# Reordering the head groups of a gated delta block: who turns heads, who decays, and where projection and convolution pieces are put

## The chip, the cores and the metric

The program runs on one core of a Trainium2 chip. The metric is the device time of one execution in microseconds (us). Three runs of the kernel before took 3005.72, 3003.19 and 3003.97 us; the median is 3003.97. Each core has TensorE (PE), VectorE (DVE), ScalarE (ACT), GpSimd (POOL) and SyncE (SP), which issues the DMAs. Each engine takes its instructions in program order; semaphores hold one engine until another has done its part.

## The reference

A first block on 512 tokens of 1024 channels (and 256 tokens of context), then two transformer layers. The change touches only the first block, and there the gated delta rule of eight heads, forwards and backwards:

```python
qkv = jax.nn.silu(_short_conv(qkv, conv_w))          # 5 taps along the tokens
q, k = _l2_norm(q), _l2_norm(k)
o_f, s_f = _gated_delta_rule(q, k, v, g[0], beta[0], s0_f)
...
decay = jnp.exp(jnp.where(incl, g[..., :, None] - g[..., None, :], -jnp.inf))
a_mat = jnp.where(strict, jnp.einsum('bhncd,bhnsd->bhncs', kb, k) * decay, 0.0)
sol = lax.linalg.triangular_solve(eye + a_mat, rhs, left_side=True, lower=True, unit_diagonal=True)
...
def step(state, inp):
    v_new = u_i - jnp.einsum('bhcd,bhdv->bhcv', w_i, state)
    o_i = (jnp.einsum('bhcd,bhdv->bhcv', q_i, state) + jnp.einsum('bhcs,bhsv->bhcv', qk_i, v_new))
    state = state * jnp.exp(gl_i)[..., None, None] + jnp.einsum('bhcd,bhcv->bhdv', k_i, v_new)
    return state, o_i
```

For each chunk of tokens a matrix of decayed key products is built and its unit triangular system inverted; then a scan carries the state from chunk to chunk. Everything is float32.

## The kernel before

The eight heads are taken two at a time, in four groups (G = 0 to 3). Tokens and context are six tiles of 128; a tile is also the chunk of the delta rule here. With two heads and two directions there are four matrices per tile. The order of every engine's work is written out by hand, one function per engine: pe_group, act_group, dve_group, pool_group, sp_group. A group has four stretches.

**Tile loop** (t = 0 to 5). PE: `rows(t)` writes the argument of the decay into bank 4 (the only bank for it; it waits for dec_ready of tile t-1), `turn_heads(t)` transposes keys, queries and values into banks 3 and 7, `products(t)` multiplies keys with keys and queries into banks 5 and 6. ACT: `decays(t)` takes four exponentials from bank 4; `squares(t)` squares the turned heads and copies keys and values out (it waits for tk_ready and tv_ready, which `turn_heads(t)` raises). DVE: `norms(t)`, `scores(t)` and `system(t)` build the system matrix `bt[t]`. SP writes the 32x32 blocks of each system to DRAM.

**The small inverse.** SP loads the diagonal blocks back as 48 rows, DVE inverts 16x16 blocks there step by step (`invert`), SP writes them out and loads them into the tile `inverse` (the e of the code), for which PE waits before `turn_inverse(0)`.

**Level steps** (i = 0 to 17). Three levels of six tiles merge the small inverses: `turn_inverse(i)` on PE, `turned(i)` on ACT, `product(i)` on PE, `product(i)` on ACT, `correction(i)` on PE, and a subtraction on DVE. Steps 0 to 5 are the first level, 6 to 11 the inner one, 12 to 17 the last. The scan's first tiles begin inside (`renew`, `grow`), and DVE copies the start state from the banks in `state_start`.

**Scan** (n = 1 to 5). Per step: `against` on PE (state with keys), `residual` on DVE, `renew` on PE, `renewed` on ACT, `grow` on PE, `new_state` on DVE, and for four steps `answer` and `inner`, summed by `out_sum`.

Between these, PE does the projection of the next group: `slab_parts` yields one unit after another, a unit being three matmuls of 512 columns (L149 to L151, split into high and low parts) or six of 256 for the context. A slab has eight units, and four more where it has context; the six slabs of a group are q, k, v, k, v, q with 64 units in all. `fills[G]` are the units of the next group; `take(fill, n)` does n of them in the tile loop, `take(fill, 99)` all the rest behind it, and `later` holds the first units of the group after that, done in the level steps and the scan. The weights of a slab come by DMA into `weights_raw`; ACT copies the high part (`split_hi`, L137), DVE subtracts it to get the low part (`split_lo`, L142), and PE waits for that (raw_read) before the slab's first unit. ACT takes a finished slab out of its bank (`act_raw`), starts its convolution with the center tap (`act_center`), DVE adds the other taps as pieces (`conv_ops`, taken one or more at a time with `take(conv, n)`), and ACT ends it with a silu (`act_head`). A table load (ACT_TABLE_LOAD) stands ahead of the first instruction on ACT whose function the loaded table lacks.

Behind the fourth group comes the tail (pe_tail, act_tail, dve_tail), where each head's output is scaled, turned and gated; `NORMED` says behind which slab a head is turned.

## Time and profile before

| | us |
|---|---|
| runs | 3005.72, 3003.19, 3003.97 |
| the profiled execution | 3005.72 |
| its span | 3004.1 |
| PE busy | 2901.5 |
| DVE busy | 2131.3 |
| ACT busy | 1395.2 |
| POOL busy | 456.1 |

The mean granted clock of TensorE over the span is 0.989. The span runs from the first to the last instruction; 1.6 us lie around it. The four groups take the stretch from about 122 to 595 us, so most of the span (the two layers) is not touched by the change. In a row of a timeline stand the start in us from the span's start, the time taken by all instructions of the row together, engine, line, operation, output and inputs, shape and count, and in brackets how long the engine sat idle before it and who released it.

### The profile page before, as it was taken

The page shows a single profiled execution, that of the slowest core. Times are in us where ns is not written, and L with a number is a line of the kernel's source. Part 1 is how long each engine was busy: PE and PEld are TensorE (multiplying, and loading weights), DVE is VectorE, ACT ScalarE, POOL GpSimd, SP SyncE. Part 2 cuts the span into 40 slices and gives each one's busy share as a digit, 9 for nine tenths or more (in the row PEclk, how much of TensorE's full clock was granted, in tenths as well). Part 3 has the DMA queues.
Part 4 walks back from the last instruction along what each step waited for, and adds up shares of the span by engine and source line. Part 5 has one row for each costly group of instructions (what it writes and reads, how often), then busy time and mean ns, then how long its engine had stood idle before and what let it go on. Part 6 is the DMA issues. An engine that isn't in the chain of part 4 may idle for free.

```text
span 3004.1 us, 50795 instructions
## 1 busy us (share of the span) xinstructions
PE 2901.5 (97%) x18548; PEld 2497.6 (83%) x18548; DVE 2131.3 (71%) x3193; ACT 1395.2 (46%) x2305; POOL 456.1 (15%) x356
## 2 busy tenths in 40 slices
PE   7999999899999999999999999899999999999998
PEld 3888888777799988777799988799888777899886
DVE  5677676355699845987799845899547886899535
ACT  3645555454366522334456522566323335566422
POOL 0113122184600011000300012100110000200012
PEclk9999999999999999999999999999999999999998
DMA  6212022123223322222322323233222322323322
GB/s 258 64 42 63 22 57 57 28 88 116 93 101 108 105 96 80 92 92 77 105 98 98 115 92 108 71 111 102 97 88 92 98 77 86 105 98 112 105 96 73
DMA packets 97245, 275.11 MB, mean 92 GB/s; under 512 B 35712, under 2 KB 36864, under 8 KB 95760
## 3 DMA queue, kind: packets, MB, share of 16 engines
q1 hardware_dynamic: 94016, 267.89, 27.3%
q10 hardware_dynamic: 2768, 4.25, 0.4%
q8 instruction: 93, 1.52, 0.2%
q0 software_dynamic: 320, 1.05, 0.1%
q14 instruction: 48, 0.39, 0.0%
HBM read 267.88 MB, written 5.28 MB: 91 GB/s over the span
## 4 chain that ended last, share of the span: by engine, by line
PE 83%; DVE 7%; ACT 3%; issue 2%; DMA 0%; ACTq 0%; DVEq 0%; POOL 0%; SPq 0%; POOLq 0%
PE bank L149 16%; PE bank L151 16%; PE bank L150 16%; PE bank L2053 8%; PE bank L2054 8%; PE bank L2055 8%; DVE weights_lo L142 1%; PE bank L1616 1%; DVE short_conv L1152 1%; ACT weights_hi L137 1%; PE bank L1679 1%; PE bank L2544 1%; PE bank L1630 1%; PE bank L2565 1%; PE bank L2555 1%
## 5 line engine op out<-in xcount | busy, mean ns | idle before, releaser
L142 DVE TENSOR_TENSOR weights_lo<-weights_raw,weights_hi 128x1024 fp32r<-128x1024 f32 (+2 forms) x258 | 397.5, 1541 | 323.2 <-ACT weights_hi L137 319.8
L137 ACT ACTIVATE weights_hi<-weights_raw 128x1024 fp32r<-128x1024 f32 (+2 forms) x250 | 285.3, 1141 | 433.3 <-PE bank L151 426.2
L149 PE MATMUL bank<-x_hi,weights_hi 128*128 128x512 f32 x832 | 336.3, 404 | 5.9 <-DVE x_lo L1943 4.2
L151 PE MATMUL bank<-x_hi,weights_lo 128*128 128x512 f32 x832 | 325.9, 392 | 0.0
L150 PE MATMUL bank<-x_lo,weights_hi 128*128 128x512 f32 x832 | 324.7, 390 | 0.0
L2053 PE MATMUL bank<-sum_hi,block_hi 128*128 128x256 f32 x960 | 270.7, 282 | 5.0 <-ACT bank L2205 3.7
L150 PE MATMUL bank<-hidden_lo,weights_hi 128*128 128x512 f32 x704 | 273.9, 389 | 0.0
L149 PE MATMUL bank<-hidden_hi,weights_hi 128*128 128x512 f32 x704 | 273.9, 389 | 0.0
L151 PE MATMUL bank<-hidden_hi,weights_lo 128*128 128x512 f32 x704 | 273.9, 389 | 0.0
L2054 PE MATMUL bank<-sum_lo,block_hi 128*128 128x256 f32 x960 | 270.2, 281 | 0.0
L2055 PE MATMUL bank<-sum_hi,block_lo 128*128 128x256 f32 x960 | 269.0, 280 | 0.0
L149 PE MATMUL bank<-normed_hi,weights_hi 128*128 128x512 f32 (+1 forms) x512 | 196.1, 383 | 8.0 <-ACT grid L1004 7.0
L2053 PE MATMUL bank<-x_hi,block_hi 128*128 128x256 f32 x640 | 181.5, 284 | 13.7 <-DVE block_lo L2357 7.7
L149 PEld LDWEIGHTS bank<-x_hi,weights_hi 128*128 128x128 f32 x832 | 156.9, 189 | 40.6 <-issue 4.8
L150 PE MATMUL bank<-normed_lo,weights_hi 128*128 128x512 f32 (+1 forms) x512 | 188.1, 367 | 0.0
L151 PE MATMUL bank<-normed_hi,weights_lo 128*128 128x512 f32 (+1 forms) x512 | 187.9, 367 | 0.0
L2053 PEld LDWEIGHTS bank<-sum_hi,block_hi 128*128 128x128 f32 x960 | 180.9, 188 | 6.5 <-ACT bank L2205 4.4
L151 PEld LDWEIGHTS bank<-x_hi,weights_lo 128*128 128x128 f32 x832 | 156.4, 188 | 33.9
L150 PEld LDWEIGHTS bank<-x_lo,weights_hi 128*128 128x128 f32 x832 | 156.9, 189 | 31.0 <-issue 1.7
L2055 PEld LDWEIGHTS bank<-sum_hi,block_lo 128*128 128x128 f32 x960 | 181.2, 189 | 0.0
L2054 PEld LDWEIGHTS bank<-sum_lo,block_hi 128*128 128x128 f32 x960 | 180.9, 188 | 0.0
L2053 PE MATMUL bank<-x_hi,plain_block_hi 128*128 128x256 f32 x640 | 179.8, 281 | 0.8 <-DVE plain_block_lo L2362 0.8
(436 smaller groups left out, 7328.0 us busy)
## 6 DMA issues: line engine op xcount, KB each, us to landing
...
```

The costliest lines, as they stand in the source:

```text
L137: nc.scalar.activation(K.wh[:, slot, 0:cols], K.raw[:, slot, 0:cols], ACT.Copy).then_inc(S.wh_ready, 1)
L142: nc.vector.tensor_tensor(K.wl[:, slot, 0:cols], K.raw[:, slot, 0:cols], K.wh[:, slot, 0:cols].bitcast(F32), ALU.subtract).then_inc(S.raw_ ...
L149: nc.tensor.matmul(out, K.wh[:, slot, a:b], xh, start=start, stop=False)
L150: nc.tensor.matmul(out, K.wh[:, slot, a:b], xl, start=False, stop=False)
L151: return nc.tensor.matmul(out, K.wl[:, slot, a:b], xh, start=False, stop=stop)
L1152: ins = nc.vector.scalar_tensor_tensor(out=acc[:, base + lo:base + hi], in0=K.hv[i][:, base + lo + k - 2:base + hi + k - 2], scalar=K.wk[: ...
L1616: last = nc.tensor.transpose(pb[turn_bank(i)][:, 128 * q:128 * q + 128], K.e[:, q, t, :], K.ident[:, :])
L1630: last = nc.tensor.matmul(pb[3 + i % 2][own, 64 * q:64 * q + 64], K.bl[t][own, q, :] if i < STEPS_FIRST else K.bt[t][own, q, own], K.dd[ow ...
L1679: last = nc.tensor.matmul(pb[scan_bank(n, d)][:, part(j)], K.e[:, c, t, :], K.rr[:, c, :] if n else K.vs[:, t, j, :], start=True, stop=True)
L2053: nc.tensor.matmul(out, hi[:, a], x[0][:, k, :], start=start and k == 0, stop=False, skip_group_check=True)
L2054: nc.tensor.matmul(out, hi[:, a], x[1][:, k, :], start=False, stop=False, skip_group_check=True)
L2055: last = nc.tensor.matmul(out, lo[:, a], x[0][:, k, :], start=False, stop=(k == 3), skip_group_check=True)
```

## The change

Nothing is computed otherwise; instructions are placed elsewhere.

- ACT, tile loop: `squares(0)` ahead of the loop; in it `squares(t+1)` ahead of `decays(t)`. The evacuation of the next group's first slab and the high part of slab 2 (`next_begun`) go from the scan to the start of the group; `act_raw` of slab 1 goes from behind the loop into it (t = 3).
- PE, tile loop: heads, rows and products of tile 0 ahead of the loop; in it the fill unit first, then `turn_heads(t+1)`, `rows(t+1)`, `products(t+1)`.
- DVE, tile loop: `norms` one tile ahead, the low part of slab 2 behind `norms(0)`, that of slab 3 behind `system(4)`.
- `later`: 20 units (before 16) in the first two groups, 16 (before 8) in the third, 16 as before in the fourth. One in each of steps 13 to 17 (before in 6 to 11, 16 and 17), three in each scan step while they last.
- Convolution pieces on DVE: 6 (before 8) behind the inversion, one per level step to step 5 and two from step 6, none left for the scan (before ten). `state_start` stands behind the last level step and its pieces (before behind step 16's subtraction).
- ACT, levels: a head is ended and the next one's center started in steps 2, 8 and 12 (before in 0/1, 12/13 and 16/17), the last two heads in scan steps 2 and 4.
- Tail: head 0 is turned behind entry 9 instead of 10.

```diff
--- before.py
+++ after.py
@@ -427,7 +427,7 @@
 
 SPLIT_AT = {11: 0, 13: 1, 15: 2, 17: 3, 20: 4, 22: 5, 24: 6, 26: 7}
 
-NORMED = {TAIL.index(("u", m)) + (1 if m else 2): m for m in range(8)}
+NORMED = {TAIL.index(("u", m)) + 1: m for m in range(8)}
 GATED = {TAIL.index(("w", n)): tuple(range(8 + 4 * n, 12 + 4 * n)) for n in range(2)}
 GATED.update({i: GATED.get(i, ()) + (m,) for i, m in NORMED.items()})
 GATE_ORDER = tuple(y for i, entry in LATE for y in GATED.get(i, ()))
@@ -825,14 +825,6 @@
         act_head(act, 0, 5)
         act_sum_rows(act)
 
-    def next_begun(act, G):
-
-        if G + 1 < GROUPS:
-            act_raw(act, G + 1, 0, True)
-        else:
-            act_gate(act, 0, True)
-        split_hi(act, DN_SLAB + 6 * G + 8, 0, 1024)
-
     def act_group(act, G):
         more = G + 1 < GROUPS
 
@@ -861,18 +853,26 @@
                 last = nc.scalar.activation(K.decs[t % 2][:, c, :], pb[4][:, 128 * c:128 * c + 128], ACT.Exp,
                                             bias=K.ncum[:, t, at:at + 1])
             last.then_inc(S.dec_ready, 1)
+        if more:
+            act_raw(act, G + 1, 0, True)
+        else:
+            act_gate(act, 0, True)
+            split_hi(act, s, 0, 1024)
+            act_gate(act, 1)
+        squares(0)
+        if more:
+            split_hi(act, s, 0, 1024)
+            act_center(act, G + 1, 0)
         if G == 0:
-            next_begun(act, 0)
             act.wait_ge(S.gate_step, GATE_STEPS)
         for t in range(TILES):
+            if t + 1 < TILES:
+                squares(t + 1)
             decays(t)
-            squares(t)
+            if t == 3 and more:
+                act_raw(act, G + 1, 1)
         if more:
-            act_raw(act, G + 1, 1)
-            act_center(act, G + 1, 0)
             act_center(act, G + 1, 1)
-        else:
-            act_gate(act, 1)
         act.wait_ge(S.dve_step, (NORM_STEPS + SMALL_STEPS) * G + 2 * TILES)
         nc.scalar.activation(K.knorm[:, :, :], K.ssq[:, :, 0:2], ACT.Sqrt).then_inc(S.knorm_ready, 1)
         act.wait_ge(S.bt_ready, TILES * G + TILES + CREDIT)
@@ -941,10 +941,10 @@
                 renewed(0, i - STEPS_INNER - 3)
             if i == 3:
                 split_hi(act, DN_SLAB + 6 * G + 13 if more else TAIL_SLAB + 9, 1, 1024)
-            if more and i in (0, 12, 16):
-                act_head(act, G + 1, {0: 1, 12: 2, 16: 3}[i])
-            if more and i in (1, 13, 17):
-                act_center(act, G + 1, {1: 3, 13: 4, 17: 5}[i])
+            if more and i in (2, 8, 12):
+                head = {2: 1, 8: 2, 12: 3}[i]
+                act_head(act, G + 1, head)
+                act_center(act, G + 1, head + 2)
         for n, (f, b, x) in enumerate(scan_steps()):
             if n == 0:
                 continue
@@ -952,11 +952,8 @@
             renewed(n, 1)
             if x is not None:
                 state_out(x, (f, b))
-            if more and n == 3:
-                act_head(act, G + 1, 4)
-            if more and n == 4:
-                next_begun(act, G + 1)
-                act_head(act, G + 1, 5)
+            if more and n in (2, 4):
+                act_head(act, G + 1, 3 + n // 2)
 
     def ctx_bank(G, i):
         return pb[2 + i % 2 if G == 0 else 2][:, 0:CTX]
@@ -1196,14 +1193,16 @@
                                                      in1=wide(pb[5 + t % 2][:, 128 * j:128 * j + 128], 1, 2),
                                                      op0=ALU.mult, op1=ALU.mult)
             ins.then_inc(S.bt_ready, 1)
-        if G == 0:
-            split_lo(dve, s, 0, 1024)
+        norms(0)
+        split_lo(dve, s, 0, 1024)
         for t in range(TILES):
-            norms(t)
+            if t + 1 < TILES:
+                norms(t + 1)
             if t < 4:
                 scores(t)
             system(t)
-        split_lo(dve, s + 1, 1, 1024)
+            if t == 4:
+                split_lo(dve, s + 1, 1, 1024)
         nc.vector.tensor_tensor(K.tail2[:, :, :].rearrange("p t (d j) -> p t d j", j=2),
                                 K.tail_s[:, :, :].rearrange("p t (d h) -> p t d h", h=HEADS)[:, :, :, 2 * G:2 * G + 2],
                                 wide(K.n2[:, :, :], 2, 2), ALU.mult).then_inc(S.tail_ready, 1)
@@ -1244,7 +1243,7 @@
         if more:
             split_lo(dve, s + 3, 1, 1024)
             split_lo(dve, s + 4, 0, 1024)
-            take(conv, 8)
+            take(conv, 6)
         else:
             split_lo(dve, s + 5, 1, 1024)
         def state_start():
@@ -1265,13 +1264,12 @@
                     x = K.e[own, 2 * d:2 * d + 2, t, other]
                     ins = nc.vector.tensor_tensor(x, x, pb[5 + i % 2][own, 0:128].rearrange("p (j v) -> p j v", v=64), ALU.subtract)
             ins.then_inc(S.e_ready, 1)
-            if i == STEPS_LEVEL - 2:
-                state_start()
-            take(conv, 1)
+            take(conv, 1 if i < STEPS_FIRST else 2)
             if i in (2, 5) and not more:
                 split_lo(dve, s + 6 + i // 5, i // 5, 1024)
             if i == 5 and more:
                 split_lo(dve, s + 5, 1, 1024)
+        state_start()
 
         def residual(n, tiles):
 
@@ -1318,9 +1316,6 @@
                 out_sum(*before)
             if n < 5:
                 new_state(n, (f, b))
-                take(conv, 3 if n < 3 else 2)
-            if n == 4 and more:
-                split_lo(dve, s + 6, 0, 1024)
             before = (x, (f, b)) if x is not None else None
         out_sum(*before)
         take(conv, 99)
@@ -1551,7 +1546,7 @@
 
     def pe_group(pe, G, fills):
         s, v = DN_SLAB + 6 * (G + 1), DN_EVIC + 6 * (G + 1)
-        fill, later = fills[G], islice(fills[G + 1], 16 if G + 2 < GROUPS else 8 if G + 1 < GROUPS else 16)
+        fill, later = fills[G], islice(fills[G + 1], 20 if G + 2 < GROUPS else 16)
         if G == 0:
             take(fill, 8)
             pe_sum_rows(pe)
@@ -1654,11 +1649,15 @@
                     last = nc.tensor.matmul(pb[5 + i % 2][own, 64 * j:64 * j + 64], K.pp[other, i % 2, 64 * j:64 * j + 64],
                                             K.e[other, 2 * d + j, TILE_ORDER[i % TILES], other], start=True, stop=True)
             last.then_inc(S.w_ready, 1)
+        turn_heads(0)
+        rows(0)
+        products(0)
         for t in range(TILES):
-            rows(t)
-            turn_heads(t)
-            products(t)
-            take(fill, 2 if G == 0 and t < 2 else 1)
+            take(fill, 1 if G else 2)
+            if t + 1 < TILES:
+                turn_heads(t + 1)
+                rows(t + 1)
+                products(t + 1)
         take(fill, 99)
         busy(pe, pb[turn_bank(0)], 8)
         for i in range(3):
@@ -1730,8 +1729,8 @@
                 if i == STEPS_INNER + 4:
                     pe.wait_ge(S.ks_ready, 2 * (G + 1))
                 grow(0, i - STEPS_INNER - 4, TILE_ORDER[i - STEPS_INNER - 4])
-            if i >= STEPS_FIRST:
-                take(later, 1 if i < 12 or i > 15 else 0)
+            if i > STEPS_INNER:
+                take(later, 1)
         correction(STEPS_LEVEL - 1)
         for n, (f, b, x) in enumerate(scan_steps()):
             if n == 0:
@@ -1739,10 +1738,9 @@
             tiles = (f, b)
             for d, t in enumerate(tiles):
                 against(n, d, t)
-            if x is None:
-                take(later, 1)
-            else:
+            if x is not None:
                 answer(n, x, tiles)
+            take(later, 1)
             if n == 1:
                 pe.wait_ge(S.e_ready, STEPS_LEVEL * (G + 1) + CREDIT)
             for d, t in enumerate(tiles):

PE in front of the second tile of the second group (line numbers of the kernel after are its own); `sum_rows` with `row_pairs` are the argument rows, `identity` with `keys_queries` and `head_v` the turned heads. Before:

```order
L149 MATMUL bank<-normed_hi,weights_hi 128x256
L150 MATMUL bank<-normed_lo,weights_hi 128x256
L151 MATMUL bank<-normed_hi,weights_lo 128x256
L149 MATMUL bank<-normed_hi,weights_hi 128x256
L150 MATMUL bank<-normed_lo,weights_hi 128x256
L151 MATMUL bank<-normed_hi,weights_lo 128x256
L1589 MATMUL bank<-sum_rows_140,row_pairs 128x128 x4
L1591 MATMUL bank<-not_included,identity_r 128x512
L1573 MATMUL bank<-identity,keys_queries_174 128x128 x4
L1578 MATMUL bank<-identity,head_v 128x128 x2
L1601 MATMUL bank<-keys_queries_174 128x128
L1603 MATMUL bank<-keys_queries_174 128x128
```

After:

```order
L149 MATMUL bank<-normed_hi,weights_hi 128x512
L150 MATMUL bank<-normed_lo,weights_hi 128x512
L151 MATMUL bank<-normed_hi,weights_lo 128x512
L1568 MATMUL bank<-identity,keys_queries_174 128x128 x4
L1573 MATMUL bank<-identity,head_v 128x128 x2
L1584 MATMUL bank<-sum_rows_140,row_pairs 128x128 x4
L1586 MATMUL bank<-not_included,identity_r 128x512
L1596 MATMUL bank<-keys_queries_174 128x128
```

The turned heads stand in front of the argument rows, and the fill unit (L149 to L151) in front of them stems from slab 2 (512 columns) where it was the context part of slab 1.

ACT at the start of the second group; `decay` are the exponentials, `square_junk`, `decayed_keys` and `values` the squares and copies. Before:

```order
L934 ACTIVATE state_out_182<-bank,minus_exp_sum 128x128 x4
L861 ACT_TABLE_LOAD
L861 ACTIVATE decay<-bank,log_beta_less_sum 128x128 x4
L847 ACTIVATE square_junk<-bank 128x512
L849 ACTIVATE decayed_keys<-bank 128x256
L852 ACTIVATE values<-bank 128x256
L861 ACTIVATE decay_odd<-bank,log_beta_less_sum 128x128 x4
L847 ACTIVATE square_junk<-bank 128x512
L849 ACTIVATE decayed_keys<-bank 128x256
L852 ACTIVATE values<-bank 128x256
```

After:

```order
L934 ACTIVATE state_out_182<-bank,minus_exp_sum 128x128 x4
L768 ACTIVATE head_q<-bank 128x512
L839 ACTIVATE square_junk<-bank 128x512
L841 ACTIVATE decayed_keys<-bank 128x256
L844 ACTIVATE values<-bank 128x256
L137 ACTIVATE weights_hi<-weights_raw 128x1024
L791 ACTIVATE short_conv_206<-head_q,short_taps 128x512
L839 ACTIVATE square_junk<-bank 128x512
L841 ACTIVATE decayed_keys<-bank 128x256
L844 ACTIVATE values<-bank 128x256
L853 ACT_TABLE_LOAD
L853 ACTIVATE decay<-bank,log_beta_less_sum 128x128 x4
```

The table load and the first exponentials stand behind the squares of two tiles, and each later group of exponentials behind the squares of the tile after.

DVE at the last level steps of the second group. Before:

```order
L1266 TENSOR_TENSOR inverse<-inverse,bank 64x2x64 x2
L1254 COPY state_192<-bank 128x256 x2
L1152 SCALAR_TENSOR_TENSOR short_conv_206<-head_v,short_taps,short_conv_206 128x510
L1266 TENSOR_TENSOR inverse<-inverse,bank 64x2x64 x2
L1152 SCALAR_TENSOR_TENSOR short_conv_206<-head_v,short_taps,short_conv_206 128x254
L1284 SCALAR_TENSOR_TENSOR residual<-bank,minus_exp_sum,values 128x128 x4
```

After:

```order
L1265 TENSOR_TENSOR inverse<-inverse,bank 64x2x64 x2
L1149 SCALAR_TENSOR_TENSOR short_conv_207<-head_q,short_taps,short_conv_207 128x510
L1149 SCALAR_TENSOR_TENSOR short_conv_207<-head_q,short_taps,short_conv_207 128x511
L1265 TENSOR_TENSOR inverse<-inverse,bank 64x2x64 x2
L1149 SCALAR_TENSOR_TENSOR short_conv_207<-head_q,short_taps,short_conv_207 128x511
L1149 SCALAR_TENSOR_TENSOR short_conv_207<-head_q,short_taps,short_conv_207 128x510
L1253 COPY state_192<-bank 128x256 x2
L1282 SCALAR_TENSOR_TENSOR residual<-bank,minus_exp_sum,values 128x128 x4
```

The copy of the start state stands behind the last subtraction and four pieces of a query head's convolution.

## Rows read from the trace of the kernel before

**Rows 1.** The page, busy time, share and instructions of each engine.

```profile
PE 2901.5 (97%) x18548; PEld 2497.6 (83%) x18548; DVE 2131.3 (71%) x3193; ACT 1395.2 (46%) x2305; POOL 456.1 (15%) x356
```

**Rows 2.** Timeline of PE, second group's tile loop: start, us, what, idle before.

```profile
241.53 0.63 PE L1589 MATMUL bank<-sum_rows,row_pairs 32*128 32x128 f32 x4 [0.89 <-issue]
...
244.77 0.66 PE L1589 MATMUL bank<-sum_rows,row_pairs 32*128 32x128 f32 x4
...
245.69 0.60 PE L1573 MATMUL bank<-identity,keys_queries 128*128 128x128 f32 x4
...
247.16 0.36 PE L149 MATMUL bank<-normed_hi,weights_hi 128*128 128x256 f32 x1
...
248.04 0.66 PE L1589 MATMUL bank<-sum_rows,row_pairs 32*128 32x128 f32 x4
```

**Rows 3.** Timeline of ACT, the same loop.

```profile
245.89 1.14 ACT L861 ACTIVATE decay_odd<-bank,log_beta_less_sum 128x128 f32<-128x128 f32 x4 [1.10 <-PE bank L1591]
246.91 0.61 ACT L847 ACTIVATE square_junk<-bank 128x512 f32<-128x512 f32 x1
...
247.65 0.42 ACT L852 ACTIVATE values<-bank 128x256 f32<-128x256 f32 x1
...
260.13 1.10 ACT L137 ACTIVATE weights_hi<-weights_raw 128x1024 fp32r<-128x1024 f32 x1
```

**Rows 4.** Timeline of ACT, first group, table load.

```profile
123.36 1.28 ACT L861 ACT_TABLE_LOAD   x1
124.66 1.14 ACT L861 ACTIVATE decay<-bank,log_beta_less_sum 128x128 f32<-128x128 f32 x4
```

**Rows 5.** Timeline of DVE, end of the second group's tile loop.

```profile
260.94 0.87 DVE L1194 SCALAR_TENSOR_TENSOR system<-decay_odd,key_square_inverse,bank 128x256 f32<-128x256 f32 x2
261.73 1.22 DVE L142 TENSOR_TENSOR weights_lo<-weights_raw,weights_hi 128x1024 fp32r<-128x1024 f32 x1
```

**Rows 6.** Timeline of PE, second group: first and last of the filler.

```profile
259.71 0.39 PE L149 MATMUL bank<-normed_hi,weights_hi 128*128 128x512 f32 x1
...
288.84 1.95 PE L1416 MATMUL bank<-ones 128*128 128x128 f32 x16
290.62 1.47 PE L1616 MATMUL bank<-identity,inverse 128*128 128x128 f32 x12
```

**Rows 7.** Timeline of SP, second group: loads of the inverse.

```profile
285.17 2.01 SPq L653 DMA_DIRECT2D inverse<-inverse_blocks  x4
```

**Rows 8.** Timeline of PE, second group: two level steps, and the scan's start.

```profile
299.46 0.68 PE L1630 MATMUL bank<-inverse_turned,level_part 64*64 64x64 f32 x16
...
301.12 0.68 PE L1630 MATMUL bank<-inverse_turned,level_part 64*64 64x64 f32 x16
...
327.27 1.16 PE L1696 MATMUL bank<-state,keys_queries 128*128 128x128 f32 x8
```

**Rows 9.** Timeline of DVE, second group: last level steps, and the scan.

```profile
326.29 0.76 DVE L1254 COPY state<-bank 128x256 f32<-128x256 f32 x2
...
327.74 0.58 DVE L1266 TENSOR_TENSOR inverse<-inverse,bank 64x128 f32<-64x128 f32 x2
...
346.44 1.53 DVE L1152 SCALAR_TENSOR_TENSOR short_conv<-head_q,short_taps,short_conv 128x510 f32<-128x510 f32 x2
```

**Rows 10.** Timeline of ACT, second group, level steps 12 and 13.

```profile
319.08 0.83 ACT L810 ACTIVATE head_v<-short_conv 128x768 f32<-128x768 f32 x1
...
320.48 0.93 ACT L791 ACTIVATE short_conv<-head_v,short_taps 128x768 f32<-128x768 f32 x1
```

**Rows 11.** Waits of PE, 150 to 850: us in total, times, longest.

```profile
PE bank L1679 <- DVE residual L1284: 7.6, 9, 1.2
...
PE bank L1719 <- ACT new_values L922: 2.3, 4, 0.6
```

**Rows 12.** Timeline of PE, end of the second group, start of the third.

```profile
357.02 2.00 PE L1719 MATMUL bank<-new_values,decayed_scores 128*128 128x128 f32 x8 [0.56 <-ACT new_values L922]
359.91 1.08 PE L1589 MATMUL bank<-sum_rows,row_pairs 32*128 32x128 f32 x4 [0.89 <-issue]
```

## The prediction

> **What bounds the kernel now.** I read the page first, then PE's timeline through one head group, then ACT's and DVE's beside it, then the waits. The page has PE busy for 97% of the span [rows 1]: what lengthens or shortens the program is what PE waits for, and there is little to win. The change lies in the four head groups of the first block. I work through the second group, whose PE instructions begin at 241.53 and end where the third begins, at 359.91 [rows 2, 12]. It has four stretches.
>
> The tile loop: one tile takes 3.27 us, from 244.77 to 248.04, as 0.92 for the argument rows, 1.47 for the turned heads and the products (of which the four turned keys and queries 0.60, and about 0.82 the products), and 0.88 for one fill unit (three matmuls of the next group's projection, or six half as wide) [rows 2]. PE shows no idle there. ACT follows without holding it up: four exponentials take 1.14, the squares and two copies behind them 1.16 (246.91 to 248.07) [rows 3]. The last system of the group is written at 260.94 + 0.87 = 261.81 [rows 5].
>
> The filler: from there the small inverse goes out and back by DMA. PE does 42 fill units in 29.1 us (259.71 to 288.84, 0.69 each), 1.78 us of filler matmuls on ones, and turns the inverse at 290.62 [rows 6]. The last of the four loads is issued by 285.17 + 2.01 = 287.2 [rows 7] and lands at about 290. So both ways to 290.62 are about equally long.
>
> The 18 level steps: at 1.66 us without a fill unit [rows 8], 0.70 more with one. They end where the scan begins, at 327.27. There DVE has copied the start state at 326.29, before the last step's subtraction (327.74) [rows 9], and PE waits for nothing.
>
> The scan: PE waits for DVE's residual, over all groups 7.6 us in nine waits, and 2.3 us in four for ACT's new values [rows 11]. At its end, in the second and third group, matmuls go slow: eight transposed products take 2.00, and the argument rows 1.08 against 0.63 in front of the second group [rows 2, 12]. That is TensorE's lower level (1.2 GHz), it followed waits of 1.2 and 0.6 us within four, and it costs about 2.7 us each time (3.5 us of work at 1.77 times).
>
> **The change part by part.** The added and removed instructions cancel: same matmuls, same copies. All of it is order.
>
> Tile loop. Before, ACT does a tile's exponentials and then its squares; PE does rows, then turned heads. Now ACT does squares(t+1) ahead of exponentials(t), and PE turns heads(t+1) ahead of rows(t+1), and there is only one argument bank: rows(t+1) wait for exponentials(t). These stand behind squares(t+1) on ACT, which wait for heads(t+1) on PE. What PE and ACT did beside each other becomes one chain. One turn of it: turned keys and queries 0.65, then ACT 1.16 less 0.1 of overlap, exponentials 1.14, 0.1 of semaphores, makes 2.9 from PE's turn to its rows [rows 2, 3]; then 0.92 + 0.82 + 0.88. That is 5.5 us where 3.27 stood. In every tile PE idles 2.25.
>
> The first turn is worse. The first fill unit now needs slab 2, whose high part ACT writes after squares(0), 1.10, and DVE the low part after that, 1.22 [rows 3, 5]: 0.65 + 1.16 + 1.1 + 1.2 makes 4.1 after the start, and PE is there at 2.4. It waits 1.7. Then the fill unit (5.0), the turn (5.65), squares(1) (6.8), and the exponentials' table load, which before lay in idle time: the exponentials start 1.30 after it begins [rows 4]. They end at 9.2, rows(1) begin at 9.25. Rows(2) to rows(5) follow at 5.5, 5.5, 5.1 and 4.7 (the last two tiles have no queries: narrower squares, half the products): 30.05. Then argument, exponentials and system, 3.1: 33.15 after the start, against 20.3 now (261.81 - 241.53). The term is +12.9 per group, four times.
>
> The table load is the first place to weigh the Trainium skill. The row shows 1.28 for the load and 1.30 to the exponential behind it [rows 4]. "ScalarE: Activation LUTs", section "What ACT_TABLE_LOAD costs", adds a drain of about the same length again, 2.66 in all; by that the sum would be some 5.4 higher. The row decides.
>
> Behind the loop. PE's way is now 38 units (four fewer, 20 being done ahead in the scan): it reaches them 1.0 before the last system, and needs 38 x 0.69 + 1.8 = 28.2, so 27.2. The DMA way stays at about 28.0. Now it is 28.8: -0.8. The bounds are 27.2 and 30; I keep the DMA way.
>
> Levels. Six units leave steps 6 to 11 and three come to steps 13 to 15: -6 x 0.70 + 3 x 0.78 = -1.9. DVE gets two convolution pieces a step there. Two of 512 columns take 1.53 [rows 9]; a pair of 512 and 256 I put at 1.1. With 0.6 for the subtraction DVE needs 1.7 against PE's 1.66: level. But ACT now takes a finished head where DVE has only just ended it: in step 8 it waits for DVE's subtraction and pair (1.7, and some 0.6 by which DVE lags since step 5's low part), then 0.83 for the silu, 0.93 for the center [rows 10] and 0.6 for its own product, 4.7 in all; PE wants that product 2.8 after the same release. That is +1.9. In step 12, with a fill unit beside it, 0.8; in step 2 as much as the present 0.6. The start state is now copied behind the last two steps' convolution: two subtractions 1.2, two pairs of the query head 1.53 each, half of the copies' 0.76 [rows 9] make 4.7 from the release, and PE has 1.7 of work: +3.1. Bounds 1.5 and 4.5. Sum of the levels +3.9.
>
> Scan. Seven more fill units, 0.75 each, +5.3; they and the convolutions gone from between residuals cover the waits for the residual and for ACT, about 2.9 in this group, and a little more (0.3) that does not show as idle: +2.1.
>
> Together, at full clock: 12.9 - 0.8 + 3.9 + 2.1 = 18.1 a group, 54.3 for the first three. The third group also gives the scan eight units that it lacked: +1.5. In the fourth: loop 13.2 (two gate evacuations come ahead of squares(0)); eight units fewer behind it, -5.5, of which the DMA way takes 1.1 back; levels -1.9 and 0.9 for the state (no convolutions); scan +2.0. That is 9.8. In the tail the first head is turned one slab earlier, behind its own scaling instead of beside the slab: +1, bounds 0 and 2. The two slow stretches at scan ends go: -5.5. Sum 61.1.
>
> The clock. In the first tile PE will idle 5.3 of 6.9 us, in the later ones 2.25 of 5.5. The fall in rows 12 came after less idling than the first and about as much as the others, and the same waits at the end of the first group left the clock up (0.63 in rows 2). A tile's PE work of 3.3 us costs 2.4 more when slow. I take the first tile and 1.3 of the other four, 5.5 per loop, 22 in all; and after the 3.1 us wait for the state 2.3 in three groups, 7. Bounds: nothing, and 49 + 8. Sum 90.
>
> The profiled run took 3005.7: 3095.7. It is the slowest of the three runs, 1.75 over their median, so against the median I forecast 3094.
>
> **The rivals.**
>
> The clock holds after the first tile. Against it: rows 12. For it: the first group's end. Then only 4 x 2.4 is added to 61: 3075. The Trainium skill speaks for this one: "TensorE: Matmul & The Clock Gate", section "HAM oscillation", has long idle gaps of PE bring the clock down, and such a gap is only in the first tile; the falls in rows 12, after waits of about 1 us, speak against its plain form.
>
> The clock stays low through the loops: 61 + 57 = 118, 3122. Against it: at the low level PE's share of a turn grows from 60 to 70%.
>
> The loop costs only its entry. If the later tiles' chain is mostly hidden (ACT ahead of PE after the first), the loop costs 6 instead of 12.9 and no clock: 3035. Against it: the semaphores leave ACT nothing to do ahead.
>
> Not slower. PE's own work is unchanged, the page has it at 97%, and the scan's idle time is filled. If the new waits fall under PE's queue, the gain is 2.9 in three groups, 1 in the fourth and 5.5 of slow clock: 15, so 2989. This decides from where new waits cost less than 4 us a group; the wait in the tile loop alone must shrink to a third.
>
> **How the numbers follow.** Forecast 0.58; clock holds 0.20; clock low 0.10; only the entry 0.07; not slower 0.05. The range takes in the first three with the bounds of the state wait and of the DMA way: 3047 to 3122. A difference under 0.2% (6 us) can't be told from none here. Slower than that 0.95, within it 0.01, faster 0.04.
>
> **What would show it.** In the changed profile's tile loop PE waits about 2.2 us before argument rows, released by ACT's exponentials, in every tile after the first, and about 3.6 in tile 1; one wait of 1.7 before the first fill unit, released by DVE's low part. The group is some 24 us longer. A wait of 3 us stands before the state's first use, released by DVE's copy. The scan's waits for the residual are gone. PE's matmuls double in length now and then in the loop. Wrong would be: rows following the turned heads at once; the level steps longer than 40.5 us; a third group as long as now.

## The result: 3.4% slower, and where the time went

The changed kernel takes 3105.2 us (median of 4 runs, 3100.7 to 3111.8) against 3003.6 us for the kernel before in the same job: a ratio of 1.034, with a 95% interval of 1.032 to 1.0359. The profiled execution took 3102.9 us (span 3101.3) against 3005.7 before, so 97.2 us is the difference that the two traces must explain. The forecast was 3094, inside its range, 11 us short of the median and 7.2 short between the profiled executions (90.0 forecast).

The page of the changed kernel, first the engine that bounds it and then the granted clock in fortieths of the span ([rows 1] are the same lines of before):

```profile
PE 2936.9 (95%) x18548; PEld 2526.8 (81%) x18548; DVE 2130.5 (69%) x3193; ACT 1394.9 (45%) x2304; POOL 457.1 (15%) x356
...
PEclk9998989899999999999999999999999999999999
```

PE does the same 18548 matmuls. It is busy 35.4 us longer for them, and the span is 97.2 longer, so about 62 us is new waiting and about 35 us is matmuls that run longer. A figure of the clock's row covers 77.5 us; its three dips to 8 lie on the tile loops of the second, third and fourth group.

The four groups of the kernel before, each from its first turned head or rows to the next group's (columns: stretch in us, its length, then busy time and instructions of PE, PEld, DVE, ACT and POOL, then granted clock, DMA share and GB/s):

```profile
122.00:241.50 119.50, 114.51 (x1114) 99.21 (x1115) 85.35 (x217) 66.23 (x155) 23.77 (x18) 1.00 0.18 44
241.50:359.90 118.40, 112.82 (x1102) 97.94 (x1103) 87.04 (x216) 63.82 (x153) 25.61 (x20) 0.99 0.18 45
359.90:475.90 116.00, 110.45 (x1078) 95.80 (x1078) 87.11 (x216) 63.61 (x152) 25.18 (x20) 0.97 0.19 46
475.90:594.50 118.60, 116.88 (x1078) 99.75 (x1078) 59.29 (x175) 56.19 (x138) 24.40 (x20) 0.98 0.21 53
```

and the same four in the changed kernel:

```profile
121.50:269.80 148.30, 128.62 (x1139) 111.93 (x1140) 84.63 (x216) 64.38 (x153) 24.09 (x18) 0.91 0.14 36
269.80:413.20 143.40, 121.50 (x1102) 104.65 (x1102) 87.23 (x216) 64.01 (x152) 25.92 (x20) 0.90 0.15 37
413.20:554.70 141.50, 118.94 (x1078) 102.18 (x1079) 86.82 (x216) 64.62 (x153) 25.41 (x20) 0.90 0.16 37
554.70:691.00 136.30, 119.82 (x1054) 101.86 (x1054) 58.88 (x176) 56.23 (x139) 24.19 (x20) 0.91 0.18 46
```

All of the loss is here: 28.8, 25.0, 25.5 and 17.7 us, 97.0 of 97.2 (small differences elsewhere, of up to 1.2 us, cancel). The granted clock falls from 0.97 to 1.00 before to 0.90 or 0.91 in every group. ACT and DVE are busy within 2 us of before in each group; neither became the bound.

What PE waited for between 110 and 760 us in the changed kernel (engine, line, releaser: us in total, times, longest):

```profile
PE bank L1584 <- ACT decay L853: 28.1, 12, 3.5
PE bank L1584 <- ACT decay_odd L853: 14.7, 8, 2.1
PE bank L1695 <- DVE state L1253: 10.7, 4, 3.2
PE bank L1799 <- ACT delta_out L1005: 9.5, 3, 8.2
PE bank L149 <- DVE weights_lo L142: 8.5, 3, 2.9
PE bank L1643 <- ACT product L911: 5.6, 3, 1.9
```

20 waits of argument rows (L1584) for exponentials make 42.8 us: that is one for each tile after the first, in every group. The scan's waits for the residual [rows 11] are not in the list any more.

The tile loop of the second group, TensorE (start, us, engine, line, operation, tiles; in brackets the idle time before it and who ended it), to be read against [rows 2]:

```profile
269.77 0.63 PE L1568 MATMUL bank<-identity,keys_queries 128*128 128x128 f32 x4 [0.89 <-issue]
...
275.36 0.79 PE L149 MATMUL bank<-normed_hi,weights_hi 128*128 128x512 f32 x1 [2.84 <-DVE weights_lo L142]
...
276.81 1.05 PE L1568 MATMUL bank<-identity,keys_queries 128*128 128x128 f32 x4
...
281.56 1.11 PE L1584 MATMUL bank<-sum_rows,row_pairs 32*128 32x128 f32 x4 [3.27 <-ACT decay L853]
...
289.50 0.66 PE L1584 MATMUL bank<-sum_rows,row_pairs 32*128 32x128 f32 x4 [1.84 <-ACT decay_odd L853]
...
291.47 0.77 PE L149 MATMUL bank<-normed_hi,weights_hi 128*128 128x512 f32 x1
...
296.22 0.66 PE L1584 MATMUL bank<-sum_rows,row_pairs 32*128 32x128 f32 x4 [1.84 <-ACT decay L853]
```

Argument rows begin 7.94 us (281.56 to 289.50) and then 6.72 us apart where 3.27 stood in [rows 2]. Each is preceded by a wait of 1.84 for the exponentials. And the matmuls are slow for most of the way: four turned heads take 1.05 us where they took 0.60 (0.63 at the head of a group), and the first matmul of a fill unit 0.77 where 0.48 is its time at the higher level. That is the lower of TensorE's two levels (1.2 against 2.4 GHz).

ScalarE in the same turn ([rows 3, 4] are its rows before):

```profile
277.90 0.60 ACT L839 ACTIVATE square_junk<-bank 128x512 f32<-128x512 f32 x1 [4.77 <-PE bank L1568]
...
278.66 0.39 ACT L844 ACTIVATE values<-bank 128x256 f32<-128x256 f32 x1
279.06 1.28 ACT L853 ACT_TABLE_LOAD   x1
280.36 1.14 ACT L853 ACTIVATE decay<-bank,log_beta_less_sum 128x128 f32<-128x128 f32 x4
```

The chain stands here as one line after the other: the heads of tile 1 (276.81), the squares of tile 1 (277.90), two copies, the table load (1.28), the exponentials of tile 0 (280.36 + 1.14 = 281.50), the rows of tile 1 (281.56).

I read the lengths of the four stretches of each group off the first PE row of each (first head or rows; first turned inverse; first product with the start state), before and after:

| us | group 1 | group 2 | group 3 | group 4 |
|---|---|---|---|---|
| loop and filler | 51.9, 72.1 | 49.1, 68.7 | 51.1, 69.0 | 55.8, 72.4 |
| level steps | 35.8, 42.6 | 36.7, 41.2 | 36.2, 41.2 | 35.8, 34.9 |
| scan | 31.8, 33.5 | 32.6, 33.5 | 28.7, 31.2 | 26.9, 28.9 |
| whole | 119.5, 148.2 | 118.4, 143.5 | 116.0, 141.5 | 118.5, 136.3 |

### The profile page after: what moved, and what is told of

Same layout as the page of the kernel before. It is cut to its first block, busy times and chain, and to the rows that moved or that the text cites. A ratio compares the mean times of both kernels' runs of the same rounds, so it can differ in the third digit from the quotient of the medians.

```text
span 3101.3 us, 50798 instructions
## 1 busy us (share of the span) xinstructions
PE 2936.9 (95%) x18548; PEld 2526.8 (81%) x18548; DVE 2130.5 (69%) x3193; ACT 1394.9 (45%) x2304; POOL 457.1 (15%) x356
## 3 DMA queue, kind: packets, MB, share of 16 engines
q10 hardware_dynamic: 2768, 4.25, 0.4%
q0 software_dynamic: 320, 1.05, 0.1%
## 4 chain that ended last, share of the span: by engine, by line
PE 85%; DVE 6%; ACT 5%; issue 2%; SPq 1%; DMA 1%; ACTq 0%; DVEq 0%; POOL 0%; POOLq 0%
PE bank L149 16%; PE bank L151 16%; PE bank L150 16%; PE bank L2051 8%; PE bank L2052 8%; PE bank L2053 8%; DVE weights_lo L142 1%; SPq L670 1%; PE bank L1611 1%; ACT weights_hi L137 1%; DVE short_conv L1149 1%; PE bank L2542 1%; PE bank L1695 1%; PE bank L1678 1%; PE bank L1625 1%
## 5 line engine op out<-in xcount | busy, mean ns | idle before, releaser
L142 DVE TENSOR_TENSOR weights_lo<-weights_raw,weights_hi 128x1024 fp32r<-128x1024 f32 (+2 forms) x258 | 397.8, 1542 | 322.5 <-ACT weights_hi L137 318.9
L137 ACT ACTIVATE weights_hi<-weights_raw 128x1024 fp32r<-128x1024 f32 (+2 forms) x250 | 285.2, 1141 | 439.4 <-PE bank L151 432.4
L149 PE MATMUL bank<-x_hi,weights_hi 128*128 128x512 f32 x832 | 337.0, 405 | 4.5 <-DVE x_lo L1941 2.8
L151 PE MATMUL bank<-x_hi,weights_lo 128*128 128x512 f32 x832 | 326.4, 392 | 0.0
L150 PE MATMUL bank<-x_lo,weights_hi 128*128 128x512 f32 x832 | 325.3, 391 | 0.0
L150 PE MATMUL bank<-hidden_lo,weights_hi 128*128 128x512 f32 x704 | 273.9, 389 | 0.0
L149 PE MATMUL bank<-hidden_hi,weights_hi 128*128 128x512 f32 x704 | 273.9, 389 | 0.0
L151 PE MATMUL bank<-hidden_hi,weights_lo 128*128 128x512 f32 x704 | 273.9, 389 | 0.0
L149 PE MATMUL bank<-normed_hi,weights_hi 128*128 128x512 f32 (+1 forms) x512 | 205.1, 401 | 9.6 <-DVE weights_lo L142 9.6
L150 PE MATMUL bank<-normed_lo,weights_hi 128*128 128x512 f32 (+1 forms) x512 | 195.0, 381 | 0.0
L151 PE MATMUL bank<-normed_hi,weights_lo 128*128 128x512 f32 (+1 forms) x512 | 194.4, 380 | 0.0
L149 PEld LDWEIGHTS bank<-x_hi,weights_hi 128*128 128x128 f32 x832 | 157.2, 189 | 39.4 <-issue 4.9
L151 PEld LDWEIGHTS bank<-x_hi,weights_lo 128*128 128x128 f32 x832 | 156.7, 188 | 34.1
L150 PEld LDWEIGHTS bank<-x_lo,weights_hi 128*128 128x128 f32 x832 | 157.3, 189 | 31.1 <-issue 1.7
```

The costliest lines, as they stand in the source:

```text
L137: nc.scalar.activation(K.wh[:, slot, 0:cols], K.raw[:, slot, 0:cols], ACT.Copy).then_inc(S.wh_ready, 1)
L142: nc.vector.tensor_tensor(K.wl[:, slot, 0:cols], K.raw[:, slot, 0:cols], K.wh[:, slot, 0:cols].bitcast(F32), ALU.subtract).then_inc(S.raw_ ...
L149: nc.tensor.matmul(out, K.wh[:, slot, a:b], xh, start=start, stop=False)
L150: nc.tensor.matmul(out, K.wh[:, slot, a:b], xl, start=False, stop=False)
L151: return nc.tensor.matmul(out, K.wl[:, slot, a:b], xh, start=False, stop=stop)
```

## The experiments

Nine kernels ran, each beside the kernel before (medians of 3002.1 to 3003.3 us there). The theory: the loop's order makes one chain of what ran side by side, and the clock falls in its waits; the level steps lose by waits of their own; the fill units' new places cost nothing. The main rival: the loss is in the entry of the loop and in the fill units missing elsewhere.

**The tile loop put back, all else as changed.**

```diff
-            if t + 1 < TILES:
-                turn_heads(t + 1)
-                rows(t + 1)
-                products(t + 1)
+            rows(t)
+            turn_heads(t)
+            products(t)
+            take(fill, 2 if G == 0 and t < 2 else 1)
```

(with ScalarE's and VectorE's order of before, and `next_begun` and slab 2's low part in the scan.)

> The tile loop alone is put back as it was before the change, on TensorE (argument rows, turned heads, products, fill), ScalarE (exponentials, then the same tile's squares) and VectorE, with slab 2 split ahead in the scan as before; the new places of fill units, heads, centers, convolutions, the start state and the tail's first turn stay. Theory (the loop is the cost): the stretch from a group's first turned head to its first turned inverse was 72.1, 68.7, 69.0 and 72.4 us in the changed kernel against 51.9, 49.1, 51.1 and 55.8; they come back within 1 us of these, and the time falls by about 75 us to 3030 (3020 to 3036). What is left over the kernel before, some 25 us, is the levels (+4.6 a group in three) and scans. Rival (the fill units taken from behind the loop are what is missed): the stretches stay over 55 us and the time over 3060.

Measured: 3023.6 us (3021.2 to 3026.9), ratio 1.0066 [1.0049, 1.0083]. From first head to turned inverse the groups take 51.9, 47.4, 48.0 and 52.4 us, under those of before, since fewer fill units are left there. The loop is worth 81.6 us, the rest about 20. The time lies in the range of the theory, 3020 to 3036, and the rival's 55 and 3060 are far off.

**Only the two orders swapped back.**

```diff
-            if t + 1 < TILES:
-                squares(t + 1)
             decays(t)
+            if t + 1 < TILES:
+                squares(t + 1)
...
-                turn_heads(t + 1)
                 rows(t + 1)
+                turn_heads(t + 1)
```

> The changed kernel with two swaps only: TensorE computes rows(t+1) before the turned heads(t+1), ScalarE does exponentials(t) before squares(t+1). The rest of the loop stays (first fill unit behind slab 2's split in the group, norms(t+1) ahead of scores(t) on VectorE). Theory (one chain instead of two side by side, and the clock that falls in its waits): the waits before argument rows, 42.8 us over all groups, go to under 6, turns come back to about 3.3 us, and of the some 20 us a loop only the entry is left, about 6 (the wait for slab 2's low part, 2.8, and a slow stretch behind it): the time falls by 50 to 58 us, to about 3051. Rival (the loss is the entry and what follows from it): it falls by less than 20 us.

Measured: 3058.9 us (3055.1 to 3061.6), 46.3 less than the changed kernel. The rival's limit of 20 is passed, but the theory's 50 to 58 is missed too: the time is 8 us above its 3051. The rows' waits for exponentials fell from 42.8 to 11.1 us (9.8 and 1.3), not under 6, and the trace shows a wait that I had not expected. TensorE ahead of the sixth tile's rows in the second group, and ScalarE before it:

```profile
282.26 1.11 PE L1584 MATMUL bank<-sum_rows,row_pairs 32*128 32x128 f32 x4 [2.39 <-ACT decay L853]
```
```profile
279.35 1.07 ACT L137 ACTIVATE weights_hi<-weights_raw 128x1024 fp32r<-128x1024 f32 x1
280.30 0.61 ACT L768 ACTIVATE head_k<-bank 128x512 f32<-128x512 f32 x1
...
281.04 1.17 ACT L853 ACTIVATE decay<-bank,log_beta_less_sum 128x128 f32<-128x128 f32 x4
```

The split of a slab and the evacuation of a head, 1.7 us together, now stand ahead of the fifth tile's exponentials, where the changed kernel has them in a longer turn. So one chain was cut and a smaller one, with a wait of 2.39 and slow rows (1.11 instead of 0.66) behind it, remained. What is left of the loop's 81.6 is some 35 us. In the second group, whose loop and filler take 58.6 us against 47.4 with the whole loop put back, the 11.2 are 2.85 for the entry's wait, 3.3 for three later waits (2.39, 0.46, 0.45), and, by my estimate from the matmuls' lengths, about 5 for slow matmuls behind the two long ones. Which of the two swaps matters more was not tested.

**Filler matmuls in the loop's waits.** This separates the wait from the clock.

```diff
+            if t == 0:
+                busy(pe, pb[6], 12)
             take(fill, 1 if G else 2)
             if t + 1 < TILES:
                 turn_heads(t + 1)
+                if t > 0:
+                    pe.wait_ge(S.bt_ready, TILES * G + t + CREDIT)
+                busy(pe, pb[6 - t % 2], 7 if t else 14)
                 rows(t + 1)
```

> The changed kernel with filler matmuls on ones (128 columns) in TensorE's waits: 12 ahead of the first fill unit, 14 ahead of rows(1), 7 ahead of each later tile's rows, into the bank of the coming products. They compute nothing that is used. Theory (the granted clock falls because TensorE idles between turned heads and rows): the fillers fit the waits (7 at 0.22 us are 1.5 of 1.6 to 1.8), every real matmul of the loop stays at full speed (0.39 for 512 columns, never 0.63), and the 7.6 us that a loop's matmuls take longer than before goes: 4 x 7.6 = 30 us less, about 3075. Rival (the length of matmuls in the loop has nothing to do with idling, or the fillers run over): the time stays at 3105 or rises.

Measured: 3075.2 us (3074.9 to 3076.3), 30.0 less than the changed kernel, with 54 more matmuls in each group (the trace counts each twice) of which nothing is used. The second group of this kernel, as a whole and in one turn:

```profile
262.70:398.50 135.80, 125.11 (x1210) 110.58 (x1211) 87.86 (x216) 64.02 (x152) 25.95 (x20) 0.99 0.15 39
```
```profile
275.86 0.60 PE L1568 MATMUL bank<-identity,keys_queries 128*128 128x128 f32 x4
...
276.52 1.73 PE L1411 MATMUL bank<-ones 128*128 128x128 f32 x14
278.73 0.66 PE L1584 MATMUL bank<-sum_rows,row_pairs 32*128 32x128 f32 x4 [0.49 <-ACT decay_odd L853]
...
280.46 0.48 PE L149 MATMUL bank<-normed_hi,weights_hi 128*128 128x512 f32 x1
```

All 30 us that the expectation named came. The clock is 0.99 instead of 0.90, the turned heads 0.60 instead of 1.05, the fill matmul 0.48 instead of 0.77. The rows follow each other by 5.38, 5.37, 4.95 and 4.49: that is the chain alone, and it was forecast as 5.5, 5.5, 5.1 and 4.7.

**The start state copied where it was before.**

```diff
+            if i == STEPS_LEVEL - 2:
+                state_start()
             take(conv, 1 if i < STEPS_FIRST else 2)
...
-        state_start()
```

> The changed kernel with the start state copied ahead of the last two level steps' convolutions, where the kernel before copies it. Theory: the wait of 3.2 us before the state's first use goes in three groups, and with it the slow stretch behind it (eight products in 2.08 us instead of 1.06, three fill matmuls at 0.63 instead of 0.40: about 2 us), so the time falls by 3 x 5.1 = 15 us to 3090. Rival (the wait only moves): VectorE has the same work before the first residual, so TensorE waits for the last subtraction or the residual instead, and the time falls by less than 5.

Measured: 3097.6 us (3096.6 to 3102.0), 7.6 less: more than the rival's limit of 5, and half of the 15 that the theory forecast. First the changed kernel at the end of its level steps, TensorE and then VectorE:

```profile
379.75 2.08 PE L1695 MATMUL bank<-state,keys_queries 128*128 128x128 f32 x8 [3.18 <-DVE state L1253]
381.47 0.77 PE L149 MATMUL bank<-normed_hi,weights_hi 128*128 128x512 f32 x1
```
```profile
377.08 0.58 DVE L1265 TENSOR_TENSOR inverse<-inverse,bank 64x128 f32<-64x128 f32 x2
377.70 1.53 DVE L1149 SCALAR_TENSOR_TENSOR short_conv<-head_q,short_taps,short_conv 128x511 f32<-128x511 f32 x2
379.27 0.76 DVE L1253 COPY state<-bank 128x256 f32<-128x256 f32 x2
```

and the kernel with the early copy:

```profile
378.35 1.14 PE L1679 MATMUL bank<-residual,inverse 128*128 128x128 f32 x8 [2.34 <-DVE residual L1283]
```
```profile
376.02 1.54 DVE L1149 SCALAR_TENSOR_TENSOR short_conv<-head_q,short_taps,short_conv 128x511 f32<-128x511 f32 x2
377.59 1.13 DVE L1283 SCALAR_TENSOR_TENSOR residual<-bank,minus_exp_sum,values 128x128 f32<-128x128 f32 x4
```

In the changed kernel the copy of the state (379.27) stands behind two convolutions and TensorE waits 3.18. With the copy in front the same two convolutions (376.02, 1.54) stand ahead of the residual instead, and TensorE waits 2.34 there. In the three groups with convolutions the wait moved by most of its length: there it is the convolutions in VectorE's queue that cost, not the place of the copy. The fourth group has none; there the wait of 1.1 us for the state is gone and the level steps are 1.2 shorter (33.7 for 34.9). The gain that is left comes from the shorter waits (7.0 us for the residual instead of 10.7 for the state, over all groups) and from the clock, which stays up behind them in the second group (1.16 for the eight products instead of 2.08).

**Heads, centers, convolutions and the state as before, the loop as changed.** The complement of the first experiment.

```diff
-            if more and i in (2, 8, 12):
...
+            if more and i in (0, 12, 16):
+                act_head(act, G + 1, {0: 1, 12: 2, 16: 3}[i])
+            if more and i in (1, 13, 17):
+                act_center(act, G + 1, {1: 3, 13: 4, 17: 5}[i])
...
-            take(conv, 1 if i < STEPS_FIRST else 2)
+            if i == STEPS_LEVEL - 2:
+                state_start()
+            take(conv, 1)
```

> The changed kernel with heads, centers, convolutions and the start state in level steps and scan where they stood before; the new tile loop, the new places of fill units and the tail's first turn stay. The fill units alone cost nothing (3000.2 when only they moved) and the kernel with all but the loop stood at 3023.6, so these steps are worth 23.5 us if they add to the loop. Theory (they add): 3105.2 - 23.5 = 3082 (3078 to 3086), level steps back from 41.2 to about 35 us a group, scans about as in the fill-only kernel. Rival (the late convolutions and slow stretches overlap with the loop's, so that part is counted twice): a fall of less than 15 us, over 3090.

Measured: 3080.6 us (3078.3 to 3082.0), 24.6 less. The parts add: 23.5 by one path, 24.6 by the other. Level steps take 33.7 to 35.0 us. The waits for the state's copy (10.7 us) are gone, and of those for ScalarE's products (9.7 us in all) one of 1.1 is left.

**The fill units' new places alone, in the kernel before.**

```diff
-        fill, later = ..., islice(fills[G + 1], 16 if G + 2 < GROUPS else 8 if G + 1 < GROUPS else 16)
+        fill, later = ..., islice(fills[G + 1], 20 if G + 2 < GROUPS else 16)
...
-            if i >= STEPS_FIRST:
-                take(later, 1 if i < 12 or i > 15 else 0)
+            if i > STEPS_INNER:
+                take(later, 1)
```

(and `take(later, 1)` in every scan step, as in the change.)

> The kernel before with one part of the change alone: the fill units that TensorE takes ahead (20, 20 and 16 instead of 16, 16 and 8; none in level steps 6 to 12, one in each of 13 to 17, three in every scan step). Theory: this part gains, since it covers the scan's waits for the residual (3.1 us a group) and so keeps the clock up at the ends of scans (2.7 us in two groups), while the inverse's way by DMA takes back 0.8 a group behind the loop: about 12 us less than before, 2990 (2985 to 2998). Rival (VectorE's convolutions between residuals, which stay here, make the residual late whatever TensorE does): within 5 us of before.

Measured over 5 rounds: 3000.2 us (2997.3 to 3004.3), ratio 0.9989 [0.998, 0.9998]. A gain, but of 3 us and not of 12: the theory's 2985 to 2998 is missed, and the rival's "within 5 us" came. What TensorE waited for in this kernel between 110 and 690 us:

```profile
PE bank L149 <- DVE weights_lo L142: 3.9, 1, 3.9
PE bank L1679 <- DVE residual L1284: 3.6, 6, 1.2
...
PE bank L149 <- ACT head_gate L781: 2.0, 1, 2.0
```

The residual's waits are halved (7.6 in [rows 11]), not gone; the convolutions still stand between residuals here, and in the changed kernel, where they do not, the list of waits has none for the residual. ScalarE now evacuates a slab too late for the filler: 2.0 in the fourth group, and 0.8 in each of the two before it. The groups together are 6.5 us shorter (119.3, 116.2, 115.3 and 115.1 against 119.5, 118.4, 116.0 and 118.5), but the two profiled executions are only 4.3 apart. The tail has a longer wait for a slab's low part (3.9 against 1.1) and still takes only 0.3 us more as a whole; 1.6 is lost behind it, in layers that the change does not touch. So a part of these few microseconds is the scatter of single executions.

**Slab 2's low part behind the last residual, on top of it.**

```diff
-            if n == 4 and more:
-                split_lo(dve, s + 6, 0, 1024)
...
             residual(n, (f, b))
+            if n == 5 and more:
+                split_lo(dve, s + 6, 0, 1024)
```

> The kernel with the fill units' new places alone (3000.2), and slab 2's low part split by VectorE behind the last scan step's residual instead of ahead of it. Theory: TensorE's waits for that residual (0.48 us in the second group, 1.19 in the third, and 0.56 for new values behind it) shrink, the slab is still ready at the first fill unit, which comes 2.4 us into the next group: 1 to 3 us less, 2998. Rival: the low part is then late, and the first fill unit waits for it by as much or more: 3000 to 3003.

Measured over 5 rounds: 2999.4 us (2997.0 to 3004.2), ratio 0.999 [0.9981, 0.9999]. The scans are 0.6 to 0.8 us shorter in three groups and the waits for the residual are down from 3.6 to 1.5 us in all, but against the kernel without this step nothing can be told. These two are the fastest kernels found, by 0.1%.

**GpSimd's memset later.**

```diff
-        pool.wait_ge(S.tk_ready, TILES * G + 1)
+        pool.wait_ge(S.tk_ready, TILES * G + 2)
         hold(pool, S)
         nc.gpsimd.memset(K.e[:, :, :, :], 0.0).then_inc(S.e_zeroed, 1)
```

> The changed kernel with GpSimd's zeroing of the inverse (MEMSET, 2.66 us) put behind the second tile's turned heads instead of the first's. In the changed kernel VectorE's TENSOR_SCALAR on 128x4 takes 1.46, 2.07, 2.06 and 1.11 us in the four groups when it runs beside that MEMSET, and ends when the MEMSET ends (271.17 + 2.66 = 273.83 against 271.78 + 2.07 = 273.85), and 0.17 everywhere else; slab 2's low part stands behind it. Theory (VectorE is held by GpSimd's memset): it takes 0.17, the wait before the first fill unit falls from 2.8 to about 1.0, and the time by 6 us or somewhat more, to 3098. Rival (the long one is the semaphore chain's or the first of its group whatever GpSimd does): it stays at 1.1 to 2.1 and the time at 3105.

Measured: 3099.3 us (3098.6 to 3101.1), 5.9 less. In the changed kernel VectorE and GpSimd at the second group's start:

```profile
271.06 0.69 DVE L1170 TENSOR_REDUCE head_squares<-square_junk 128x4 f32<-128x512 f32 x1 [1.40 <-ACT square_junk L839]
271.78 2.07 DVE L1172 TENSOR_SCALAR head_squares<-head_squares 128x4 f32<-128x4 f32 x1
...
274.08 1.22 DVE L142 TENSOR_TENSOR weights_lo<-weights_raw,weights_hi 128x1024 fp32r<-128x1024 f32 x1
```
```profile
271.17 2.66 POOL L1820 MEMSET inverse<- 128x3072 f32 x1
```

with the memset later, VectorE in both tiles, then GpSimd, then TensorE's first fill matmul:

```profile
271.62 0.17 DVE L1172 TENSOR_SCALAR head_squares<-head_squares 128x4 f32<-128x4 f32 x1
...
276.54 1.45 DVE L1172 TENSOR_SCALAR head_squares<-head_squares 128x4 f32<-128x4 f32 x1
```
```profile
275.31 2.66 POOL L1820 MEMSET inverse<- 128x3072 f32 x1 [4.25 <-PE bank L1568]
```
```profile
273.75 0.50 PE L149 MATMUL bank<-normed_hi,weights_hi 128*128 128x512 f32 x1 [1.39 <-DVE weights_lo L142]
```

The long TENSOR_SCALAR went with the memset: from tile 0, where it ended at 273.85 with the memset at 273.83, to tile 1, where it ends at 277.99 with the memset at 277.97. The first fill unit now waits 1.39 instead of 2.84, and its matmul takes 0.50 instead of 0.79. The theory's cause held; the wait was forecast at 1.0 and is 1.39. The fourth group gained nothing (72.4 us from first head to turned inverse in both), though its wait fell from 2.85 to 1.91.

**The table loaded in idle time.**

```diff
             act_center(act, G + 1, 0)
+        nc.scalar.activation(K.decs[1][:, 0, 0:1], K.eps[:, 0:1], ACT.Exp)
```

> The changed kernel with one more exponential, of one element per partition, on ScalarE ahead of squares(1), where ScalarE is idle for 4.8 us; its result is overwritten. Theory: the table load of 1.28 us moves into that idle time, the wait before rows(1) falls from 3.3 to about 2.0 and the time by 4 x 1.3 = 5 us, to 3100. Rival (another load, back, is needed for the squares, or rows(1) wait for something else): rows(1) as late as now, time at 3105.

Measured: 3102.3 us (3094.2 to 3103.6), 3.0 less, with a scatter as wide as the forecast gain. The load moved, and the rows' waits for the even buffer fell from 28.1 to 22.5 us as they should. But the second group still took 143.6 us: its rows(1) came 10.4 us after the start instead of 11.8, and the later turns were 7.3, 6.9, 6.5 and 6.0 instead of 7.9, 6.7, 6.0 and 4.5. A microsecond saved in the chain shifted which matmuls were slow. In a loop whose clock goes up and down a single saving of this size can't be read from the time.

## The prediction, step by step

**Right: the mechanism of the chain, and its size in the second group.** The loop was forecast at full clock as 33.15 us from its start to the last system. With the fillers, where the clock stays up, it takes 34.05 in the second group (262.66 to 296.71) against 20.28 before: +13.8 for the forecast +12.9. In this sum the first fill unit comes 1.5 late (see below), and the rest is about 0.6 shorter than forecast. The waits before rows came where they were forecast and somewhat shorter (3.27 in tile 1 for 3.6; 1.63 to 1.84 later for 2.25).

**Mis-sized: the first group's loop, taken at the same +12.9.** The changed loop takes two fill units in every tile of the first group, the loop of before only in the first two. With the fillers it costs +15.6 us there (21.6 before, 37.2), and behind the loop the four units gave back no more than in the other groups (-1.1). Nor did TensorE wait for slab 2 in this group, though the forecast put the 1.7 of the next paragraph there too. The step that failed is "+12.9 per group, four times".

**Mis-sized: the first fill unit's wait, 2.84 for 1.7.** The step put slab 2's low part right behind the high one. It forgot that norms(0) are now ahead of it on VectorE, and among them the TENSOR_SCALAR that is held as long as GpSimd's memset runs: 2.07 instead of 0.17. With the memset later the fill unit begins 4.14 us after the group's start (269.61 to 273.75), where 4.1 was forecast; in the changed kernel it is 5.59. The trace of before had the sign of it, in VectorE's row for the same instruction in the first tile (0.86 us in the second group, 1.28 in the third and fourth), where no matmul waited for it:

```profile
245.00 0.86 DVE L1175 TENSOR_SCALAR head_squares<-head_squares 128x4 f32<-128x4 f32 x1
```

The miss is 1.1 us in each of the last three groups (2.84, 2.84, 2.85).

**Mis-sized: the loop's clock, 5.5 a group forecast.** The loop to the last rows takes 36.9 us in the second group and 30.9 with the fillers, 6.0; the filler stretch behind it 31.8 and 30.25, another 1.6, since the fifth rows also follow a wait and the first fill matmuls behind them are slow. 7.6 in all. Over the four groups the fillers take 5.8, 7.6, 7.9 and 8.3 off this stretch, 29.7 us for the forecast 22. This miss of 7.7 is as large as the 7.2 that the forecast lacked; the others, up and down, nearly cancel. The rival in which the clock holds after the first tile (3075) fell: in the second and third turn, after waits of 1.84 alone, fill matmuls stand at 0.77 again (291.47). That the kernel with the fillers came to 3075 too does not speak for this rival, whose number is for a kernel without them. It bears out the forecast's sum without the loops' clock: 3005.7 + 61 + 7 = 3073.7 against 3075.4 for the profiled execution of that kernel. So close a total is partly luck: the first group's loop and the memset were put too low, the way behind the loop and the first group's scan too high. (The rival in which the loop costs only its entry comes by its own figures to 3037, not 3035: 61.1 less 4 x 6.9.) The page "TensorE: Matmul & The Clock Gate" of the Trainium skill, section "HAM oscillation", has the clock fall in a loop with long idle gaps; the trace agrees for the entry, and shows it for a chain of gaps under 2 us too.

**Mis-sized: the DMA way behind the loop, 28.0.** The forecast kept the inverse's way by DMA as the bound at 28.0 us from the last system, and TensorE's way at 27.2. (The working's own figures, 38 x 0.69 + 1.8 - 1.0, make 27.0 and not 27.2.) With the fillers it takes 27.08 (296.71 to 323.79) and TensorE waits for nothing there, so the DMA way is at most as long: its last load is issued 24.0 us after the last system (320.73), against 25.4 before. The kernel with the fill units alone moved takes 27.1 as well. The changed kernel's 28.65 is that way with slow matmuls in its first part. The term was 0.9 too high. Why the way by DMA came out shorter than before is open.

**Near in sum, mis-sized in one part: the level steps.** +3.9 was forecast for the second group and +4.6 came. The waits are 1.87 in step 8 (forecast 1.9), 0.90 in step 12 (0.8), 3.18 before the state (3.1). The slow stretch behind the state's wait, which falls into the scan, was put at 2.3; the eight products and the fill unit behind them take 3.35 us (379.75 to 383.10), where the kernel with the early copy needs 1.86 (374.15 to 376.01), so 1.5. One of the signs that the forecast named as contrary did appear: the level steps are longer than 40.5, at 41.2 in the second and third group and 42.6 in the first. In the second group, against the kernel with only the level steps put back (35.0, with 1.7 of waits), the 7.0 of waits leave 0.9 over. That is what the list of waits does not count around a wait: the product matmuls of step 8 begin 2.55 us behind the row before them (357.71 to 360.26) where undisturbed steps have 0.51, 2.04 more for a listed wait of 1.87, and the rows behind a wait are 0.04 to 0.25 further apart than elsewhere. The first group's other 1.3 us are clock, for which the forecast had no term: the same wait for step 8's product is followed there by slow matmuls. First group, then second:

```profile
215.42 0.75 PE L1643 MATMUL bank<-inverse,product 64*64 64x64 f32 x16 [1.87 <-ACT product L911]
216.10 1.11 PE L1611 MATMUL bank<-identity,inverse 128*128 128x128 f32 x4
...
360.26 0.68 PE L1643 MATMUL bank<-inverse,product 64*64 64x64 f32 x16 [1.87 <-ACT product L911]
360.87 0.66 PE L1611 MATMUL bank<-identity,inverse 128*128 128x128 f32 x4
```

**The scan.** +2.1, less 2.7 for the slow stretch that was to go, plus the clock after the state's wait, was 1.7 for the second group; 0.85 came. In the first group 4.4 was forecast and 1.7 came. The residual's waits are gone, as forecast.

**The tail.** +1, measured +1.15 (from the last group's end to the last head turned: 102.26 against 101.11). The wait changed its name: 7.0 for the grid before, 8.15 for the first scaled head now. The agreement is in part luck: in the other seven kernels with the new order this stretch is 0.4 us shorter to 1.2 longer than in the changed one.

By group the forecast was 25.9, 23.1, 24.7 and 15.3, and 28.8, 25.1, 25.5 and 17.7 came: each is too low, by 0.8 to 2.9. The loops' clock is in all of them and the memset's wait in the last three. The first group's excess, the largest, is 2.7 in its loop and filler (+20.3 for +17.6) and 2.9 in its level steps (+6.8 for +3.9), less 2.7 in its scan.
